# Seven half products for four outputs: the up projection of a transformer trunk by Strassen's scheme

## What was changed

Pairs 0 and 1 of each layer are computed as before. For pairs 2 to 21 the weights of a pair are seen as a 2 x 2 matrix of blocks (`a` and `g`, each by input tiles 0 to 3 and 4 to 7), and h2 as 2 x 2 blocks (input tiles 0 to 3 and 4 to 7, tokens 0 to 319 and 320 to 639). Winograd's form of Strassen's scheme gives the four output blocks from seven half products instead of eight. A half product is 4 input tiles x 3 = 12 matmuls of 320 columns, so a pair is 84 matmuls.

- GpSimd makes the sums of weight blocks (four operations on 128x512 per pair), once per layer the sums of the h2 blocks (four operations on 4 tiles x 320 tokens, after four adds of 128x640 that put h2 together again), and the product of `a` with the SiLU gate (128x640), which DVE did before.
- ACT and DVE round and split 3584 columns of weights per pair (1024, 1536 and 1024) instead of 2048. ACT also copies the first half product out of PSUM, and DVE makes five sums of output halves of 320 columns.
- The sums of h2 take the place of x in SBUF: ACT's queue stores x in DRAM tile by tile as it is made, and loads it again beside the last pair.
- Loops over pairs are unrolled on PE, ACT and DVE; the down projection's rounded weights lie elsewhere in the same tile.

The diff, cut to its core:

```diff
+            step = pool_chain
+            for l in range(DEPTH):
+                EARLY, MIX, LAST, OUT, UP, DOWN = (CHUNK0[l] + c for c in (C_EARLY, C_MIX, C_D, C_OUT, C_UP, C_DOWN))
+                step.layer(l)
+
+                def weight_sums(s):
+
+                    i = UP + N_PLAIN + s
+                    pool.wait_ge(landed[i % N_SLOT], 32 * (i // N_SLOT + 1))
+                    if s >= 2:
+                        wait_part(pool, l, s - 2, 6)
+                    elif s:
+                        pool.wait_ge(late_done, l * 4 + 4)
+                    else:
+                        wait_event(pool, l, EV_OUT)
+                    a1, a2, g1, g2 = (RING[:, i % N_SLOT, 512 * b:512 * b + 512] for b in range(4))
+                    s1, s2, s4 = (SUMS_W[s % 2][:, 512 * b:512 * b + 512] for b in range(3))
+                    step.mark(pool.tensor_tensor(s1, g1, g2, ALU.add))
+                    step.mark(pool.tensor_tensor(g1, a1, g1, ALU.add))
+                    step.settle(pool)
+                    step.mark(pool.tensor_tensor(s2, s1, a1, ALU.add))
+                    step.settle(pool)
+                    pool.tensor_tensor(s4, s2, a2, ALU.add).then_inc(sums_made, 1)
+
+                def gated(j):
+
+                    pool.wait_ge(g_silu, l * FT + j + 1)
+                    wait_taken(pool, l, G_UP + 2 * j)
+                    pool.tensor_tensor(ZT[:, j, :], FB[j % 2][0], FB[j % 2][1], ALU.mult).then_inc(act_done, 1)
+
+                weight_sums(0)
+                pool.wait_ge(h_ready, l * 16 + 16)
+                for h in range(2):
+                    pool.wait_ge(x_parked[h], l * 64 + 64)
+                for k in range(0, KT, 2):
+                    step.mark(pool.tensor_tensor(XT[:, k, :], as_f32(HH_R[:, k, :]), as_f32(HL_R[:, k, :]), ALU.add))
+                step.settle(pool)
+                b12, b22 = T_RAW["t3"], T_RAW["t2"]
+                pool.tensor_tensor(T_RAW["t1"], T_RAW["t1"], b12, ALU.subtract).then_inc(t_made, 1)
+                pool.tensor_tensor(b12, b12, b22, ALU.subtract).then_inc(t_made, 1)
+                pool.wait_ge(t_made, l * 4 + 2)
+                pool.tensor_tensor(b22, b22, T_RAW["t1"], ALU.add).then_inc(t_made, 1)
+                pool.wait_ge(t_made, l * 4 + 3)
+                pool.tensor_tensor(T_RAW["t4"], T_RAW["t4"], b22, ALU.subtract).then_inc(t_made, 1)
+                for s in range(N_STRASSEN):
+                    if s + 1 < N_STRASSEN:
+                        weight_sums(s + 1)
+                    if s:
+                        gated(N_PLAIN + s - 1)
+                gated(FT - 1)
+                if l + 1 < DEPTH:
+                    pool.memset(ST[:, :, :, NT - 1, :], 0.0).then_inc(zero_set, 1)
+                step.end(pool)
...
+                def half_product(out, w_hi, w_lo, hi, lo, onto=False, fresh=False):
+
+                    for k in range(KH):
+                        release(pe.matmul(out, w_hi[k], hi[:, k, :], start=not onto and k == 0, stop=False, skip_group_check=onto), fresh and k == 0)
+                        pe.matmul(out, w_hi[k], lo[:, k, :], start=False, stop=False, skip_group_check=onto)
+                        ins = pe.matmul(out, w_lo[k], hi[:, k, :], start=False, stop=k == KH - 1, skip_group_check=onto)
+                    ins.then_inc(pe_done, 1)
+
+                def strassen(s):
+
+                    j = N_PLAIN + s
+                    ga, gg = G_UP + 2 * j, G_UP + 2 * j + 1
+                    a0, a1 = (PS[:, use(ga)[0], o:o + H2] for o in (EDGE - H2, EDGE))
+                    g0, g1 = (PS[:, use(gg)[0], o:o + H2] for o in (EDGE - H2, EDGE))
+                    ring = RING_R[:, (UP + j) % N_SLOT, :]
+                    w_a = [W_A[s % 2][:, b // 2, b % 2 * P:b % 2 * P + P] for b in range(KT)]
+                    w_sg = [W_SG[:, b * P:b * P + P] for b in range(KT)]
+                    w_sums = [W_SUMS[s % 2][:, b * P:b * P + P] for b in range(12)]
+                    lo_a, lo_sg = ([ring[:, 1024 * h + b * P:1024 * h + b * P + P] for b in range(KT)] for h in range(2))
+                    lo_sums = [SUMS_W_R[s % 2][:, b * P:b * P + P] for b in range(12)]
+                    b11, b21, b22 = ((HH_R[:, k, t], HL_R[:, k, t]) for k, t in (T_AT["t1"], T_AT["t4"], T_AT["t2"]))
+                    t1, t2, t3, t4 = ((T_HI[n], T_LO[n]) for n in ("t1", "t2", "t3", "t4"))
+
+                    wait_room(pe, l, ga)
+                    lo_ready(u_strassen(s, 0))
+                    half_product(a0, w_a[0:4], lo_a[0:4], *b11, fresh=True)
+                    wait_room(pe, l, gg)
+                    lo_ready(u_strassen(s, 1))
+                    if s == 0:
+                        pe.wait_ge(t_lo, l * 4 + 1)
+                    half_product(g1, w_sums[4:8], lo_sums[4:8], *t2)
+                    lo_ready(u_strassen(s, 2))
+                    if s == 0:
+                        pe.wait_ge(t_lo, l * 4 + 2)
+                    half_product(g0, w_sg[0:4], lo_sg[0:4], *t3)
+                    if s == 0:
+                        pe.wait_ge(t_lo, l * 4 + 4)
+                    half_product(a1, w_sums[0:4], lo_sums[0:4], *t1)
+                    pe.wait_ge(first_kept, l * N_STRASSEN + s + 1)
+                    half_product(a0, w_a[4:8], lo_a[4:8], *b21, True)
+                    pe.wait_ge(out_sum, 5 * (l * N_STRASSEN + s) + 2)
+                    half_product(g0, w_sg[4:8], lo_sg[4:8], *t4, True)
+                    pe.wait_ge(out_sum, 5 * (l * N_STRASSEN + s) + 3)
+                    half_product(a1, w_sums[8:12], lo_sums[8:12], *b22, True)
...
+                        whole = XT[:, k, :] if which else x
+                        if which and k in (1, 5):
+                            act.wait_ge(x_parked[k // 4], l * 64 + 64)
                         for s, (a, b) in enumerate(SEG):
-                            ins = act.activation(x[:, a:b], x[:, a:b], ACT.Identity, bias=MOD[:, shift + k, s:s + 1], scale=gain[:, k, s:s + 1])
+                            ins = act.activation(whole[:, a:b], x[:, a:b], ACT.Identity, bias=MOD[:, shift + k, s:s + 1], scale=gain[:, k, s:s + 1])
...
+                def park(k):
+
+                    act.dma_start(XD[:, k * T:(k + 1) * T], XT[:, k, :]).then_inc(x_parked[k // 4], 16)
...
+                def round_sums(s, i):
+
+                    at = (UP + N_PLAIN + s) % N_SLOT
+                    if i == 0:
+                        chunk_in(UP + N_PLAIN + s)
+                        act.activation(W_A[s % 2], RING[:, at, 0:1024].rearrange("p (a n) -> p a n", n=256), ACT.Copy).then_inc(hi_made, 1)
+                        return
+                    act.wait_ge(sums_made, l * N_STRASSEN + s + 1)
+                    if i == 1:
+                        act.activation(W_SUMS[s % 2], SUMS_W[s % 2], ACT.Copy).then_inc(hi_made, 1)
+                    else:
+                        act.activation(W_SG, RING[:, at, 1024:2048], ACT.Copy).then_inc(hi_made, 1)
+
+                def round_t(n, made):
+                    act.wait_ge(t_made, l * 4 + made)
+                    act.activation(T_HI[n], T_RAW[n], ACT.Copy).then_inc(t_hi, 1)
...
+                for s in range(N_STRASSEN):
+                    if s:
+                        centre(s + 1, 0)
+                    wait_part(act, l, s, 0)
+                    act.activation(FIRST_A[s % 2], PS[:, use(G_UP + 2 * (N_PLAIN + s))[0], EDGE - H2:EDGE], ACT.Copy).then_inc(first_kept, 1)
+                    silu(s + 1)
+                    if s + 1 < N_STRASSEN:
+                        round_sums(s + 1, 0)
+                        round_sums(s + 1, 1)
+                        wait_part(act, l, s, 5)
+                        round_sums(s + 1, 2)
+                    else:
+                        down_unit(0)
+                        wait_part(act, l, s, 5)
+                        for a, b in ((0, 4), (4, 8)):
+                            act.dma_start(XT[:, a:b, :], XD.rearrange("p (k t) -> p k t", k=KT)[:, a:b, :]).then_inc(x_again, 16)
+                        round_d(0, 2)
+                    centre(s + 2, 1)
+                round_d(2, 4)
+                centre(FT - 1, 0)
+                wait_part(act, l, N_STRASSEN - 1, 6)
+                down_unit(1)
+                round_d(4, 6)
+                silu(FT - 1)
+                round_d(6, FT)
...
+                def sums_lo(s, i):
+
+                    at = (UP + N_PLAIN + s) % N_SLOT
+                    if i == 0:
+                        v.wait_ge(sums_made, l * N_STRASSEN + s + 1)
+                        rest, value = (r[:, at, 0:1024].rearrange("p (a n) -> p a n", n=256) for r in (RING_R, RING))
+                        lo(u_strassen(s, 0), rest, value, W_A[s % 2])
+                    elif i == 1:
+                        lo(u_strassen(s, 1), SUMS_W_R[s % 2], SUMS_W[s % 2], W_SUMS[s % 2])
+                    else:
+                        lo(u_strassen(s, 2), RING_R[:, at, 1024:2048], RING[:, at, 1024:2048], W_SG)
+
+                def t_rest(i, n):
```

(133 more changed lines are left out.)

52 lines of the change are left out of this document (32 added, 20 removed).

## The program it belongs to

```python
D_MODEL, SEQ, DEC_SEQ, DEPTH = 1024, 128, 512, 2
D_FF = 11 * D_MODEL // 4                      # 2816

def conv_ffn(h, w_up, conv_w, conv_b, w_down):
    u = h @ w_up                              # (t, 1024) @ (1024, 5632)
    pad = CONV_WIDTH // 2
    t = u.shape[1]
    up = jnp.pad(u, ((0, 0), (pad, pad), (0, 0)))
    u = sum(up[:, j:j + t] * conv_w[j] for j in range(CONV_WIDTH)) + conv_b
    a, g = jnp.split(u, 2, axis=-1)
    return (jax.nn.silu(g) * a) @ w_down

# in trunk_layer, after the mixers and the output projection:
    x = x + g1 * mixed
    h2 = rms_norm(x, p['norm2_g']) * (1 + sc2) + sh2
    x = x + g2 * conv_ffn(h2, p['w_up'], p['conv_w'], p['conv_b'], p['w_down'])
```

## The kernel as it stood

| | before |
|---|---|
| runs, us | 2556.71, 2564.41, 2564.66 (median 2564.41) |
| span of the profiled execution, us | 2556.0 (the fastest run took 2556.71) |
| PE (TensorE) matmul busy | 2444.7 us, 96% |
| PE weight load busy | 2283.7 us, 89% |
| DVE busy | 1360.0 us, 53% |
| ACT busy | 928.1 us, 36% |
| POOL busy | 2.2 us, 0% |
| mean granted TensorE clock | 0.983 of full speed |
| DMA | 228.52 MB, mean 89 GB/s |

### Profiler output for the unedited kernel

How to read it: one execution, slowest core, us unless ns; L and a number is a source line. 1 busy time by engine, 2 the same in 40 slices (tenths; PEclk the granted TensorE clock), 3 DMA queues, 4 the chain that set the end, 5 groups by cost and what they waited for, 6 DMA issues and landing times. The chain is left out here.

```text
span 2556.0 us, 50394 instructions
## 1 busy us (share of the span) xinstructions
PE 2444.7 (96%) x22026; PEld 2283.7 (89%) x22026; DVE 1360.0 (53%) x2102; ACT 928.1 (36%) x1296; POOL 2.2 (0%) x6
## 2 busy tenths in 40 slices
PE   6999998899999999999989999979999999999998
PEld 4999776889999999999989996768899989999998
DVE  4134475986754555463242436678775655454621
ACT  4244554222153433342143545542222443333410
POOL 0000000000000000000000000000000000000000
PEclk8999998999999999999999999989999999999999
DMA  8545111222254222223244431112222612222221
GB/s 275 187 155 176 37 45 32 53 53 53 62 163 120 83 67 82 66 62 98 74 140 124 132 100 34 52 32 53 53 64 78 213 54 83 66 82 61 68 77 66
DMA packets 323606, 228.52 MB, mean 89 GB/s; under 512 B 17952, under 2 KB 317024, under 8 KB 322656
## 3 DMA queue, kind: packets, MB, share of 16 engines
q1 hardware_dynamic: 317584, 211.32, 28.3%
q10 hardware_dynamic: 5840, 14.51, 1.7%
HBM read 215.44 MB, written 10.35 MB: 88 GB/s over the span
## 5 line engine op out<-in xcount | busy, mean ns | idle before, releaser
L706 PE MATMUL PS<-HH_split,WHI_split 128*128 128x320 f32 x3168 | 995.9, 314 | 13.1 <-DVE HL_split L1788 10.4
L708 PE MATMUL PS<-HH_split,RING_split 128*128 128x320 f32 x3136 | 973.5, 310 | 0.0
L707 PE MATMUL PS<-HL_split,WHI_split 128*128 128x320 f32 x2912 | 905.3, 311 | 0.0
L706 PEld LDWEIGHTS PS<-HH_split,WHI_split 128*128 128x128 f32 x3168 | 599.5, 189 | 26.1 <-issue 15.1
L708 PEld LDWEIGHTS PS<-HH_split,RING_split 128*128 128x128 f32 x3136 | 592.5, 189 | 0.0
L707 PEld LDWEIGHTS PS<-HL_split,WHI_split 128*128 128x128 f32 x2912 | 551.8, 189 | 0.3
L1813 DVE TENSOR_TENSOR RING_split<-RING,WHI_split 128x1024 fp32r<-128x1024 f32 (+2 forms) x202 | 271.8, 1347 | 470.7 <-ACT WHI_split L1542 235.8
L707 PE MATMUL PS<-ZT_split,WHI_split 128*128 128x320 f32 x1208 | 373.5, 309 | 0.0
L707 PEld LDWEIGHTS PS<-ZT_split,WHI_split 128*128 128x128 f32 x1208 | 227.1, 188 | 0.0
L1542 ACT ACTIVATE WHI_split<-RING 128x1024 fp32r<-128x1024 f32 x88 | 93.2, 1060 | 290.3 <-PE PS L708 290.3
L1820 DVE TENSOR_TENSOR RING_split<-RING,WHI_split 128x1024 fp32r<-128x1024 f32 x52 | 62.3, 1224 | 227.3 <-ACT WHI_split L1255 227.0
(11 more groups left out here) (242 smaller groups left out, 3299.2 us busy)
## 6 DMA issues: line engine op xcount, KB each, us to landing
RING<-in_w_in SPq DMA_DIRECT2D x96, 512.0 KB, 4.0
RING<-in_w_up SPq DMA_DIRECT2D x88, 512.0 KB, 5.0
RING<-in_w_ada SPq DMA_DIRECT2D x80, 512.0 KB, 6.2
RING<-in_w_down SPq DMA_DIRECT2D x32, 384.0 KB, 3.4
RING<-in_w_in SPq DMA_DIRECT2D x40, 256.0 KB, 3.3
RING<-in_w_down SPq DMA_DIRECT2D x32, 320.0 KB, 3.9
RING<-in_w_out SPq DMA_DIRECT2D x16, 512.0 KB, 4.6
ZT<-in_w_ada SPq DMA_DIRECT2D x8, 1024.0 KB, 9.8
```

The lines of the kernel that those rows point to most:

```text
L706: release(pe.matmul(out, w_hi, hi[:, a:b], start=begin, stop=False), fresh and a == 0)
L707: pe.matmul(out, w_hi, lo[:, a:b], start=False, stop=False)
L708: ins = pe.matmul(out, w_lo, hi[:, a:b], start=False, stop=end)
```

## Timing with the edit

Change in run time: -1.1%.

The changed kernel takes 2531.76 us in the median (2530.97 to 2534.08, 4 runs) against 2562.88 us (2556.71 to 2564.66, 4 runs) for the kernel before: a ratio of 0.9886, 95% interval 0.987 to 0.9902. That is 31 us less, 25 to 33 us by the interval.

A forecast was written before the change was run, and what follows sets the result against it. TensorE was taken to set the time, with the other engines keeping up: 2564 - 70 (fewer matmuls) + 22 (given back) = 2516 us. The stated prediction was 2513 us, range 2492 to 2556 us.

The forecast's parts named there:

- 70 us for 480 matmuls in 40 pairs: Up projection, Strassen pairs: twelve fewer matmuls per pair take away 70 us, all on the path if other engines keep up.
- DVE, forecast at 11.0 us per pair: Strassen pairs: DVE's rests 4.2, taps 4.5 and five sums 2.3 us make 11.0 of 12.3 us, fitting narrowly.
- 3.5 times slower than DVE: Strassen pairs: GpSimd's 2688 columns take 3.5 us at DVE's rate, so it may be 3.5 times slower before holding up a pair.
- Given back at the entry: First Strassen pair: sums of h2 pass GpSimd, ACT and DVE within 28 us of pairs 0 and 1, perhaps 3 us waiting.
- The rival of the prediction: GpSimd and DVE collide at SBUF; a pair takes 15 us, 58 us more, 2622 us; slower by over 0.3% given 0.09.
- Given back at the exit: After the last pair: taps and rests that used to be hidden stand before the down projection, 5 us per layer.
- Waiting for x to be stored: Before the up projection: normalising waits for x to be stored, 2 us per layer.
- small waits between the seven products: Within Strassen pairs: small waits between the seven half products cost 1 us per layer.
- 22 us were forecast as given back: Both layers together: waiting for h2 sums, storing x, work after the last pair and small waits return 22 us.

## Afterwards

### Why the prediction was nearly right, and where it was not

The prediction was 2513 us with a range of 2492 to 2556 us, and 86% for faster; the kernel takes 2531.8 us. Direction and range held, but the gain was forecast as 51 us and is 31. The forecast's own sum gives 2516 us; no term stands for the other 3.

- **Main cause.** TensorE sets the time of the up projection, and a pair takes 84 matmuls instead of 96. From 880 to 1108 us TensorE is never idle, at one matmul per 0.147 us, and a pair went from 14.08 to 12.32 us. That is 70 us for 480 matmuls in 40 pairs, as forecast. With one half product per pair computed twice the kernel takes 2597.2 us, 65.4 us more than the changed kernel (71 us by the ratios to the kernel before, measured beside each): the saving was real and is lost when the work returns.
- **DVE, forecast at 11.0 us per pair.** It is 10.4 us (DVE is busy 192.51 of 228 us, times 12.32). The sums of 320 columns take 0.49 us each, 2.5 us for five, where 2.3 us were estimated. It fits, as forecast.
- **GpSimd.** It was allowed to be 3.5 times slower than DVE before it would hold up a pair. Measured: 1.60 + 3 x 1.30 us for the weight sums and 1.58 us for the gate product, 7.1 us per pair, so it does not. The Trainium skill, GPSIMD Engine Reference, side-by-side cycle accounting, has a tensor_tensor add of 2048 columns 1.96 times as long on GpSimd as on DVE. The product of 128x640 took 1582 ns here against 825 ns on DVE, 1.92 times as long, which agrees.
- **Given back at the entry: the step that failed.** It said that the sums of h2 would pass "within the 28 us of pairs 0 and 1", with 3 us of waiting. The up projection had been taken to start at about 847 us in the kernel before, but TensorE's first matmul of it is at 829.7 us there. Pair 0 starts with the first tile of h2, and GpSimd may begin only with the last. In the changed kernel TensorE's first matmul is at 831.3 us, h2 is complete at 846.3 and pair 1 ends at 862: the cover is 16 us, and GpSimd's eight operations alone need 18 us undisturbed (4 x 1.58 + 4 x 2.98 = 18.2 us). The step worked out neither. Measured loss: 13.1 us per layer, 9.3 of idle and 3.8 behind it, at low clock and in restarts. With GpSimd's sums left out, and the other work on the blocks kept, the up projection was 12.5 us shorter and the kernel took 2503.1 us, 28.7 us less.
- **The rival of the prediction, that GpSimd and DVE hinder each other,** was put where DVE is 11 us busy per pair, and there it costs nothing: TensorE stays full. It shows at the entry: DVE's rest of 128x1024 took 3.99 us beside GpSimd's sums and 1.23 us when GpSimd only wrote. But with GpSimd kept as long on writes alone, the kernel took 2527.1 us, 4.7 us less: the blocking is a quarter of the entry's loss (3.3 of 13.1 us per layer, by the up projection's length in the trace). The larger part is GpSimd's own speed and its late start. Adding tile by tile, as h2 comes, ended the sums 6.5 us earlier but shortened the up projection by only 3.3 us per layer: DVE's normalising, beside the adds, finished h2 2.1 us later, and a later wait for a weight rest grew from 2.4 to 3.5 us. That kernel took 2523.3 us.
- **Given back at the exit, forecast 5 us per layer.** It is 8.1 us: 4.4 us of idle, the rest low clock and restarts. Right in kind, too small in size; TensorE does wait there for rests of gated tiles. By its trace the kernel before had seven of the gated tiles' rests done ahead of the down projection (four at 1120 us, three at 1134); now their room holds sums of h2 until the last pair, and only two are. Changing the order of the work there brought nothing (2531.3 us). With most of the last pair's taps left out the kernel took 2525.6 us, 6.1 us less, with 0.4 us less idle time and the clock at 1.00 instead of 0.79. What sets the pace at the exit, the load of ACT and DVE or latency, stays open.
- **Waiting for x to be stored, forecast 2 us, and small waits between the seven products, 1 us per layer.** Neither exists: from DVE's last add to x to the first matmul of pair 0 it is 10.3 us before and after, and the stretch of Strassen pairs has no idle time.

So 22 us were forecast as given back, and by the trace 2 x (14.2 + 7.1) = 42.6 us were, of which 27.4 us are idle (9.3 and 4.4 us in each layer). The other 15 us, low clock and restarts after idle stretches, were in no term of the sum.

### What to carry to other kernels

Here a saving of matmuls in a stretch where TensorE is full came in at its full price, and more than half of it was lost elsewhere; look for what such a change costs at the two ends, where operands must be made before the new scheme can start and where buffers it holds were used to prepare the next stage. For such an end, write down when its input is complete, not when the stage begins, and add up the serial operations of the slowest engine between that moment and TensorE's need. Add to an idle stretch of several us what follows it: here 9.3 us of idle at the entry brought 3.8 us more at low clock and in restarts.

### What the runs showed of the hardware that was not expected

- GpSimd's operations that read SBUF and DVE's operations with two SBUF inputs stretch each other: 1.23 us became 3.99, and GpSimd's block sum of 128x1280 went from 2.98 to 4.29 us. DVE's taps, with one input in PSUM, kept their 1.00 us while GpSimd summed weights, and memsets on GpSimd left DVE's rests at 1.23 us. The Trainium skill says this in SBUF — State Buffer, who interferes with whom: two SBUF inputs contend with a GpSimd instruction that reads SBUF, not with one that only writes. These runs agree.
- At the entry 6.9 us of idle time were followed by matmuls 0.27 us apart. At the exit, TensorE idled 4.4 us in three waits (0.9, 2.9, 0.6 us) and the clock fell to 0.79 over 16 us; with 4.0 us in waits of 0.9, 2.2 and 1.0 us it stayed at 1.00, and the down projection was 3.0 us shorter. The total of idle time does not decide it: with 4.8 us in waits of 0.9, 2.9 and 1.0 us the clock was 0.89, and the down projection was 1.0 us shorter than with 4.4 us.
